# One-core transformer of ten layers: weights in one array of contiguous 1 MB slabs, and the experts' scatter in two fp32r products

**Profile.** One profiled execution on the slowest core, in us unless ns is written; L12 is line 12 of the kernel. 1 busy time (PEld: TensorE's weight loads), 2 busy tenths in 40 slices (PEclk: granted clock), 3 DMA queues, 4 the chain that ended last, 5 costly groups with the idle time before them and its releaser, 6 DMA issues.

```text
span 2253.1 us, 29020 instructions
## 1 busy us (share of the span) xinstructions
PE 2134.1 (95%) x10423; PEld 1774.9 (79%) x10423; DVE 1445.3 (64%) x1524; ACT 1212.5 (54%) x1507; POOL 41.7 (2%) x76
## 2 busy tenths in 40 slices
PE   7999995969999999999999996999999999989999
PEld 7888874758878887887788785888788799878887
DVE  5655456548898888888645566554554579585554
ACT  4444466437677767777544474544444466555443
POOL 1000001000000000000000010000000000000000
PEclk9999996869999999999999997999999999999999
DMA  9555533229999999999655551555555536405551
GB/s 274 183 178 181 175 126 108 69 80 333 342 338 338 326 341 334 338 324 348 222 187 186 186 169 56 177 190 193 168 187 186 170 115 200 154 24 183 186 187 56
DMA packets 344296, 457.07 MB, mean 203 GB/s; under 512 B 15425, under 2 KB 290222, under 8 KB 344206
## 3 DMA queue, kind: packets, MB, share of 16 engines
q1 hardware_dynamic: 343392, 455.27, 61.0%
q0 software_dynamic: 384, 0.46, 0.2%
q10 hardware_dynamic: 430, 0.15, 0.0%
HBM read 454.77 MB, written 1.05 MB: 202 GB/s over the span
## 4 chain that ended last, share of the span: by engine, by line
issue 79%; PE 16%; DVE 2%; POOL 1%; DVEq 1%; ACT 1%; POOLq 0%; ACTq 0%
PE gu L1669 2%; PE gu L1667 2%; PE gu L1668 2%; PE acc L1667 2%; PE acc L1669 2%; PE acc L1668 2%; PE acc L1734 1%; PE acc L1736 1%; PE acc L1735 1%; POOL qk_rstd L624 1%; DVE wlo L1042 0%; DVEq L1448 0%; POOL n_rstd L549 0%; DVE big L1449 0%; DVE aux L1477 0%
## 5 line engine op out<-in xcount | busy, mean ns | idle before, releaser
L1042 DVE TENSOR_TENSOR wlo<-raw,whi 128x2048 fp32r<-128x2048 f32 x437 | 1000.8, 2291 | 474.1 <-ACT whi L634 473.4
L634 ACT ACTIVATE whi<-raw 128x2048 fp32r<-128x2048 f32 x437 | 835.9, 1913 | 267.6 <-PE acc L1669 214.5
L1667 PE MATMUL gu<-whi,actA_hi 128*128 128x512 f32 x1472 | 589.1, 400 | 5.5 <-DVE actA_lo L1247 3.4
L1669 PE MATMUL gu<-whi,actA_lo 128*128 128x512 f32 x1472 | 575.0, 391 | 0.0
L1668 PE MATMUL gu<-wlo,actA_hi 128*128 128x512 f32 x1472 | 573.7, 390 | 0.0
L1667 PEld LDWEIGHTS gu<-whi,actA_hi 128*128 128x128 f32 x1472 | 277.4, 188 | 61.8 <-issue 5.4
L1669 PEld LDWEIGHTS gu<-whi,actA_lo 128*128 128x128 f32 x1472 | 277.1, 188 | 59.5
L1668 PEld LDWEIGHTS gu<-wlo,actA_hi 128*128 128x128 f32 x1472 | 277.8, 189 | 55.3 <-issue 1.7
L1667 PE MATMUL acc<-whi,hT_hi 128*128 128x512 f32 x656 | 260.3, 397 | 2.1 <-DVE hT_lo L1270 2.1
L1669 PE MATMUL acc<-whi,hT_lo 128*128 128x512 f32 x656 | 256.5, 391 | 0.0
L1668 PE MATMUL acc<-wlo,hT_hi 128*128 128x512 f32 x656 | 255.9, 390 | 0.0
(11 more groups left out here) (316 smaller groups left out, 2193.7 us busy)
## 6 DMA issues: line engine op xcount, KB each, us to landing
raw<-in_moe_w_gate SPq DMA_DIRECT2D x128, 512.0 KB, 4.7
raw<-in_moe_w_up SPq DMA_DIRECT2D x128, 512.0 KB, 5.9
raw<-in_moe_w_down SPq DMA_DIRECT2D x128, 512.0 KB, 4.8
raw<-in_ffn_w_gate SPq DMA_DIRECT2D x110, 512.0 KB, 4.0
raw<-in_ffn_w_up SPq DMA_DIRECT2D x110, 512.0 KB, 4.9
raw<-in_ffn_w_down SPq DMA_DIRECT2D x110, 512.0 KB, 4.0
raw<-in_ssm_w_in SPq DMA_DIRECT2D x48, 512.0 KB, 4.6
raw<-in_conv_w_in SPq DMA_DIRECT2D x24, 512.0 KB, 8.8
```

Source lines behind the costliest of these rows:

```text
L634: act.activation(whi[:, n0 % SPLIT], raw[:, n0 % RAW], ACT.Copy).then_inc(slab_hi, 1)
L1042: dve.tensor_tensor(wlo[:, n0 % SPLIT], raw[:, n0 % RAW], whi[:, n0 % SPLIT].bitcast(F32), ALU.subtract).then_inc(slab_split, 1)
L1667: pe.matmul(o, xh, wh, start=start, stop=False)
L1669: return pe.matmul(o, xl, wh, start=False, stop=stop)
```

**Timings so far.**

| | before |
|---|---|
| time, median of 3 runs | 2242.82 us (2242.76 to 2255.52) |
| the profiled execution's own time | 2254.79 us |
| its span in the trace | 2253.1 us |
| TensorE products busy | 2134.1 us (95%) |
| TensorE weight loads busy | 1774.9 us (79%) |
| VectorE busy | 1445.3 us (64%) |
| ScalarE busy | 1212.5 us (54%) |
| HBM read | 454.77 MB, 202 GB/s over the span |
| DMA packets | 344296, of them 290222 of 512 B to 2 KB |

**Task.**

```python
def moe_swiglu(h, router, w_gate, w_up, w_down):
...
    gates = ...                      # of the two best experts of a token, 0 for the others
    for e in range(N_EXPERTS):
        out = out + gates[:, e:e + 1] * swiglu(ht, w_gate[e], w_up[e], w_down[e])
...
def first_block(x, ...):
    for i in range(DEPTH):
        h = rmsnorm(x, norm_mix[i])
        x = x + (short_conv_mixer(h, ...) if i % 2 == 0 else mla_mixer(h, ...))
        h = rmsnorm(x, norm_ffn[i])
        x = x + (swiglu(h, ...) if i % 2 == 0 else moe_swiglu(h, ...))    # D_FF 2816, or 8 experts of 2048, top 2
```

```python
def second_block(x, ...):
    for i in range(DEPTH):
        x = x + 0.5 * swiglu_2(rms_norm(x, ffn1_norm[i]), ...)
        h = rms_norm(x, mix_norm[i])
        x = x + (moba_mixer(h, ...) if i % 2 == 0 else mamba2_mixer(h, ...))
        x = x + 0.5 * swiglu_2(rms_norm(x, ffn2_norm[i]), ...)
```

**Modification.** On the host all weights are packed into one array of slabs in the order in which the kernel uses them, 128 rows of 8 KB each, zero-filled where a slab is narrower. One transfer loads a slab, and the semaphore that announces it rises by 16 a slab and not by 32. In the experts' layer the result is kept as a rounded part (ScalarE) and a remainder (VectorE, new), and each scatter product becomes two fp32r products. All that waited for `yg` now waits for the remainder.

```diff
+WIDTHS = {"conv_in": [2048] * 12, "out": [2048] * 4, "mla_down": [1408] * 4, "mla_up": [1536] * 3 + [1024] * 4,
+          "qkv": [2048] * 12, "ssm_in": [256] + [2048] * 24, "ssm_out": [2048] * 8}
...
-        big = sb("big", [P, 12800])
+        with nc.sbuf_tensor("big", [P, 12800], F32) as big:
+            pass
+        big_r = sb("big_r", [P, 12800], F32R)
...
-        yg = area(0, D)
+        yg_hi, yg_lo = [big_r[:, D * n:D * n + D] for n in range(2)]
         pick = hT_hi[:, 2 * P:4 * P]
-        put = area(D, NT * P)
+        put = big_r[:, 2 * D:2 * D + NT * P]
         route_const, route_sel, route_cum, route_flag, rows_hi_done, rows_lo_done = [sem(n) for n in (
             "route_const", "route_sel", "route_cum", "route_flag", "rows_hi_done", "rows_lo_done")]
-        picked, gathered, xg_hi_done, xg_lo_done, yg_done, scattered = [sem(n) for n in (
-            "picked", "gathered", "xg_hi_done", "xg_lo_done", "yg_done", "scattered")]
+        picked, gathered, xg_hi_done, xg_lo_done, yg_lo_done, scattered = [sem(n) for n in (
+            "picked", "gathered", "xg_hi_done", "xg_lo_done", "yg_lo_done", "scattered")]
+        yg_hi_done = sem("yg_hi_done")
...
-            def load(s, slot, halves):
+            def load(s, slot, width):
 
                 sp.wait_ge(slab_split, s + 1)
-                for dst, src in halves(raw[:, slot]):
-                    sp.dma_start(dst, src).then_inc(raw_full[slot], 16)
-
-            def in_cols(w, c0, n, kts):
-
-                kh = (kts[0] + kts[-1] + 1) // 2 if len(kts) > 1 else None
-
-                def halves(slot):
-                    v = slot[:, 0:len(kts) * n].rearrange("p (k n) -> p k n", n=n)
-                    src = w.rearrange("(k p) n -> p k n", p=P)
-                    if kh is None:
-                        h = n // 2
-                        return [(v[:, :, 0:h], src[:, kts[0]:kts[-1] + 1, c0:c0 + h]),
-                                (v[:, :, h:n], src[:, kts[0]:kts[-1] + 1, c0 + h:c0 + n])]
-                    a0 = kh - kts[0]
-                    cols = slice(c0, c0 + n) if isinstance(c0, int) else bass.ds(c0, n)
-                    return [(v[:, 0:a0], src[:, kts[0]:kh, cols]),
-                            (v[:, a0:], src[:, kh:kts[-1] + 1, cols])]
-                return halves
+                sp.dma_start(raw[:, slot, 0:width], slab_of(s, width)).then_inc(raw_full[slot], 16)
+
+            def slab_of(s, width):
+                return a["slabs"][s if isinstance(s, int) else bass.ds(s, 1)].rearrange(
+                    "p n -> p n" if isinstance(s, int) else "o p n -> (o p) n")[:, 0:width]
 
             def ffn_loads(f):
...
-                    kind, c = ffn_kind(f, k, ex)
-                    ahead_of = c // f.C
-                    c = c % f.C + 2 * i
-
-                    def w_of(w):
-                        return w if f.experts == 1 else w[ahead_of:][bass.ds(ex, 1)].rearrange("e k n -> (e k) n")
-
-                    def halves(slot):
-                        if kind == "down":
-                            v = slot.rearrange("p (j n) -> p j n", j=2)
-                            src = w_of(f.down)[bass.ds(c * FC, FC), :].rearrange("(j p) n -> p j n", p=P)
-                            return [(v[:, j], src[:, j]) for j in (1, 0)]
-                        k0 = 0 if kind == "up_a" else 4
-                        v = slot.rearrange("p (k n) -> p k n", k=4)
-                        return [(v[:, :, h * FC:(h + 1) * FC],
-                                 w_of(w).rearrange("(k p) n -> p k n", p=P)[:, k0:k0 + 4, bass.ds(c * FC, FC)])
-                                for h, w in enumerate((f.gate, f.up))]
-                    load(f.s0 + k + 6 * i + 3 * f.C * ex, (f.s0 + k) % RAW, halves)
+                    load(f.s0 + k + 6 * i + 3 * f.C * ex, (f.s0 + k) % RAW, SLAB)
...
-                if f.kind == "conv_in":
-                    for n in range(12):
-                        c0 = (1024, 2048, 0)[n % 3] + 256 * (n // 3)
-                        load(f.s0 + n, (f.s0 + n) % RAW, in_cols(a["conv_w_in"][0], c0, 256, list(range(8))))
...
+                if f.kind == "ffn":
                     ffn_loads(f)
+                else:
+                    for n, width in enumerate(WIDTHS.get(f.kind, [])):
+                        load(f.s0 + n, (f.s0 + n) % RAW, width)
...
-                act.wait_ge(raw_full[n0 % RAW], 32 * (n0 // RAW + 1) + 32 * i + 32 * per)
+                act.wait_ge(raw_full[n0 % RAW], 16 * (n0 // RAW + 1) + 16 * i + 16 * per)
                 act.wait_ge(slab_used, n0 + 1 + RAW * i + RAW * per)
                 act.activation(whi[:, n0 % SPLIT], raw[:, n0 % RAW], ACT.Copy).then_inc(slab_hi, 1)
...
-                    act.activation(yg, acc[:, 0:2, :], ACT.Copy).then_inc(yg_done, 1)
+                    act.activation(yg_hi, acc[:, 0:2, :], ACT.Copy).then_inc(yg_hi_done, 1)
...
+                def result_lo(e):
+
+                    dve.wait_ge(yg_hi_done, e + 1)
+                    dve.tensor_tensor(yg_lo, acc[:, 0:2, :].rearrange("p b n -> p (b n)"), yg_hi.bitcast(F32),
+                                      ALU.subtract).then_inc(yg_lo_done, 1)
...
+                    if not first and k == 2:
+                        result_lo(ex - 1)
...
+                result_lo(EXPERTS - 1)
...
+                def rows_back(o, t, cs):
+                    ts = slice(t * P, (t + 1) * P)
+                    pe.matmul(o, put[:, ts], yg_hi[:, cs], start=True, stop=False)
+                    return pe.matmul(o, put[:, ts], yg_lo[:, cs], start=False, stop=True)
+
                 def scatter(n, t):
 
-                    pe.wait_ge(yg_done, n + 1)
+                    pe.wait_ge(yg_lo_done, n + 1)
                     if t:
                         pe.wait_ge(x_ready, f.x0 + 2 * n + 1)
                     for b in range(2):
-                        bs = slice(b * 512, (b + 1) * 512)
-                        ts = slice(t * P, (t + 1) * P)
-                        r = pe.matmul(acc[:, 2 + b, :], put[:, ts], yg[:, bs], start=True, stop=True)
+                        r = rows_back(acc[:, 2 + b, :], t, slice(b * 512, (b + 1) * 512))
                     r.then_inc(scattered, 1)
...
                         if c == 0 and not first:
-                            pe.wait_ge(yg_done, ex)
+                            pe.wait_ge(yg_lo_done, ex)
...
-                pe.wait_ge(yg_done, EXPERTS)
+                pe.wait_ge(yg_lo_done, EXPERTS)
                 for n in range(2):
-                    ns = slice(n * 512, (n + 1) * 512)
                     for t in range(NT):
-                        ts = slice(t * P, (t + 1) * P)
-                        r = pe.matmul(acc[:, (2, 0)[n] + t, :], put[:, ts], yg[:, ns], start=True, stop=True)
+                        r = rows_back(acc[:, (2, 0)[n] + t, :], t, slice(n * 512, (n + 1) * 512))
                     r.then_inc(scattered, 1)
...
+def slabs(v):
+
+    out = []
+
+    def rows(w, width, kts):
+
+        for c in range(0, w.shape[1], width):
+            for ks in kts:
+                block = w[P * ks[0]:P * (ks[-1] + 1), c:c + width].reshape(len(ks), P, -1)
+                out.append(block.transpose(1, 0, 2).reshape(P, -1))
+
+    def swiglu(gate, up, down):
+        chunks = gate.shape[1] // FC
+        ups, downs = [], []
+        for c in range(chunks):
+            cs = slice(c * FC, (c + 1) * FC)
+            both = np.concatenate([gate[:, cs], up[:, cs]], axis=1).reshape(2, 4, P, 2 * FC)
+            ups.append([both[h].transpose(1, 0, 2).reshape(P, -1) for h in range(2)])
+            downs.append(down[cs].reshape(2, P, D).transpose(1, 0, 2).reshape(P, -1))
+        return ups, downs
+
+    def ffn(*experts):
+        pairs = [swiglu(*e) for e in experts]
+        ups, downs = [u for p in pairs for u in p[0]], [d for p in pairs for d in p[1]]
+        out.extend(ups[0])
+        for n in range(1, len(ups)):
+            out.extend(ups[n])
+            out.append(downs[n - 1])
+        out.append(downs[-1])
+
+    halves, all_k = [[0, 1, 2, 3], [4, 5, 6, 7]], [list(range(KT))]
+    conv = v["conv_w_in"][0].reshape(D, 3, 4, 256)
+    rows(np.ascontiguousarray(conv[:, [1, 2, 0]].transpose(0, 2, 1, 3)).reshape(D, 3 * D), 256, all_k)
+    rows(v["conv_w_out"][0], 512, halves)
...
+    packed = np.zeros((len(out), P, SLAB), np.float32)
+    for n, block in enumerate(out):
+        packed[n, :, 0:block.shape[1]] = block
+    return packed
...
-    for name, value in {**inputs, **constants()}.items():
+    weights = slabs({k: np.asarray(v) for k, v in inputs.items() if k in PACKED})
+    plain = {k: v for k, v in inputs.items() if k not in PACKED}
+    for name, value in {**plain, "slabs": weights, **constants()}.items():
```

More of the change, by code:

```diff
@@ L35 @@
 F_EXPERT = 2048
+D_FF = 2816
 EXPERTS = 8
@@ L164, in __init__ @@
                     "slab", "tp", "hi", "x", "chunk", "norm")]
-                self.gate, self.up, self.down, self.C = kw.get("gate"), kw.get("up"), kw.get("down"), kw.get("C")
```

(59 more changed lines are left out.)

**Effect.** New time over old: 0.9963, so close to no change.

| | before | after |
|---|---|---|
| time, median of 20 runs each | 2245.79 us (2241.99 to 2255.52) | 2238.16 us (2235.35 to 2248.20) |
| the profiled execution's own time | 2254.79 us | 2235.53 us |

The ratio is 0.9963, 95% interval 0.9952 to 0.9975: the kernel became 0.37% faster, some 7 to 8 us. The forecast was 13.8 us, from 2242.8 to 2229 us. The time lies just inside the range of 2218 to 2239 us that went with it, but the gain is little more than half of what was summed up. The forecast had started from the 2242.8 us of three runs; against the 2245.79 us of twenty, 2229 us would be 16.8 us less, and what came is less than half of that.

What follows compares the result with a forecast made beforehand. In the experts' 563 us TensorE was taken as the limit, busy throughout, with DMA just keeping up. From 2242.8 us, 13 us for the experts and 1 us at the start were taken off: 2229 us, range 2218 to 2239.

Steps and rivals of the forecast that it cites:

- in seven experts the subtraction hides: Experts' loop: VectorE's new subtraction, about 1.28 us, costs no time, as VectorE is busy 483 of 563 us.
- The products' price: Experts' scatter: eight fp32r products, some 1.75 us, replace the plain fp32 ones; gain 1.7 to about 2 us an expert.
- The upper bound of 2 us: Scatter's gain per expert if the records' busy time, 3.75 us an expert before, is what is given back.
- The last expert: After the last of eight experts the new subtraction, about 1.28 us, is exposed.
- the 1 us of the forecast: Kernel start: ScalarE waits 1.5 us for the first slab; a quicker slab may give about 1 us.
- The supply of weights: Experts' loads: DMA busy 98% at 333 GB/s just kept up; longer contiguous runs buy headroom rather than time.
- small packets: Faster case: traffic of small packets holds TensorE back unseen, so the kernel could come near 2215 us.
- The slower end: Loads: one transfer a slab starts later or spreads worse; 2% less throughput makes experts DMA-bound, about 2255 us.
- the 13 us that the forecast expected of the experts: Eight experts: scatter gain of 13.6 to 16 us less the last exposed subtraction, net 12 to 14.5 us.

**Why the forecast of 2229 us was too low.**

**The main cause.** The change made the kernel 0.37% faster (2245.8 to 2238.2 us) because the scatter's plain fp32 products became half as long, and by no more because TensorE now waits for the remainder that VectorE computes. One expert of the loop took 75.36 us before and 74.30 us after. With the scatter's part alone it took 74.30 us and the kernel had a ratio of 0.9968 to before; with the slabs alone it took 75.36 us, ratio 1.0003. With ScalarE's copy and VectorE's subtraction of the result put ahead of the slab splits, it took 73.64 us.

**The step that failed: "in seven experts the subtraction hides".** The forecast compared VectorE's load (483 of 563 us busy) and the two slabs of distance with 1.28 us of work, and took them for enough. The subtraction itself took 1.22 us, well sized. But it is the end of a chain in program order: ScalarE's activation that follows the transposes, its rounding of a slab (1.91 us), its copy of the result (1.01 us), and on VectorE the split of a slab (2.29 us) that stands ahead of the subtraction. In one handover of the kernel after the chain runs from 629.60 us to 635.26 us, 5.66 us, while TensorE comes to the scatter at about 634.87 us, 0.44 us before it starts at 635.31 us. Before the change the scatter needed only ScalarE's copy, over at 646.49 us in one handover of that trace, and it started at 648.66 us. Moving the two results ahead of the splits took the wait away and 0.66 us off the time of an expert; over seven experts that is 4.6 us, a third of what was forecast. Over the seven handovers the exposed wait is 0.41 to 0.68 us, 0.49 us on average. The products right behind it are slow to come back to their pace: the 14 steps from one to the next from the scatter's first product on take 3.31 to 3.35 us, where they take 3.17 us without the wait. Together that is 0.62 to 0.66 us. Why the steps behind a wait are longer is not shown.

**The products' price was right.** 1.7 to 2 us had been forecast for an expert. In the timeline of the kernel before, the fp32r product ahead of two plain fp32 ones starts at 648.43 us and the second one behind them at 650.61 us. fp32r products follow one another by 0.226 to 0.227 us at full clock, so the two plain ones take 2.18 - 2 x 0.226 = 1.73 us and the four of an expert 3.46 us. The eight new ones take 8 x 0.226 = 1.81 us, a saving of 1.65 us. With the wait gone the time of an expert fell by 75.36 - 73.64 = 1.72 us. The upper bound of 2 us, from busy time, was too high, since the records of pipelined products overlap. With the products for the remainder left out too, one expert took 73.01 us; this sum gives 75.36 - (3.46 - 0.91) = 72.8 us, and the 0.2 us between them are one more step of 0.43 us in place of 0.23 us ahead of a transpose. The Trainium skill, "FP8 and Floating Point Precision", section "TensorE Precision Notes", says that true FP32 makes four passes through the array. By that rule, the trace agrees: 0.86 us against 0.226 us, 3.8 times.

**The last expert gained nothing.** The forecast took 13.6 to 16 us for eight experts and set 1.28 us against it for the last one, where the subtraction is exposed, so that expert was to give some 0.4 us. Between the two traces the experts' layer, from the end of the latent attention, became 7.4 us shorter: 0.15 us up to the first addition of an expert's result to `x`, 6.35 us over six experts, and 0.94 us from the seventh on. At the very end, from ScalarE's copy of the last result to the last pair of additions, it was 4.81 us before and 5.34 us after, a loss of 0.5 us. TensorE idles 2.37 us ahead of this scatter in place of 1.11, 1.26 us more, just what the forecast had set against it. Most of the loss is clock. The granted clock from the scatter's first product to that pair was 1.00 before and 0.66 after, and three of the seven steps between its eight products took 0.43 us in place of 0.23. With the same code and the old loads one step took 0.43 us, at a granted clock of 0.78, and the whole was 4.94 us; with the results first it was six steps, 0.54 and 5.95 us. So the change itself costs some 0.13 us there: in the run of 4.94 us the last pair came 1.14 us sooner behind the scatter's first product than before, and VectorE's four additions took 2.79 us without a gap, so the rest of the products' saving is not seen.

**The start gave less than the 1 us of the forecast.** ScalarE began its rounding 0.78 us earlier, but the first products of the first layer started at 17.85 us in place of 17.95 us: the first norm and its transposes end later than the slab. Up to the end of the first convolution the trace after was 1.3 us shorter, at a granted clock of 1.00 from 75 us on in place of 0.98. Most of that goes with the clock: at 0.98, that layer ended at 115.67 and 115.57 us with the old loads and at 115.54 us with the slabs; at 1.00, at 114.88 us with the old loads and at 114.31 to 114.41 us with the slabs. What is left for the slabs is 0.03 to 0.6 us.

**The supply of weights was judged rightly, its headroom was not.** The forecast said that larger runs would buy headroom rather than time, and that held: with a fifth of the packets and the old scatter an expert took 75.36 us as before, so small packets had not held TensorE back either. It also said that the old loads just kept up, with experts bound by DMA at 2% less. In a kernel that left the remainder and its products out, and so asked for weights faster, the old loads carried 346 GB/s at a DMA share of 1.01, and an expert took 73.00 us (one run), against 73.01 us in the same kernel with the slabs. So there was headroom of at least 3% over the 75.36 us of before, and nothing here shows where it ends. What had told the truth was that no engine waited for a transfer, which the forecast had read as well. The Trainium skill, "DMA: Bandwidth & Descriptors", section "Measured (HBM→SBUF, 128 partitions, SWDGE, issued from GpSimd)", advises to batch transfers to 1 MiB or more for at least 75% of peak, and gives 341 GB/s for 1 MB. Here, issued by SyncE with several under way (one every 1.5 us at that rate, each landing 4 us or more after its issue in the median), transfers of 512 KB carried 346 GB/s, so for this kernel it was no reason to expect time.

**The slower end** that was named, one transfer a slab starting later or spreading worse, did not happen: with the slabs alone the ratio was 1.0003, and a slab of 1 MB landed 4.8 us after its issue in the median, where the halves of the experts' and the SwiGLUs' slabs had taken 4.0 to 5.9 us.

**The sum.** Of the 13 us that the forecast expected of the experts, 7.4 us came in their layer. Of the rest about 4.6 us are the wait for the remainder, and about 0.9 us the last expert, a loss of 0.5 us in place of a gain of 0.4. Of the 1 us at the start at most 0.6 us came.

**To carry to other kernels.**

A new operation on an engine with idle time is not hidden by its length and the engine's load: follow the chain in program order, with what stands ahead of it on each engine, up to the consumer's arrival. If it arrives late, move it ahead of work that is only prefetch: here that gave 0.66 us on an expert, over half as much again as the change had given. A high DMA share (0.98 to 1.01 here) went with loads that still had headroom; in this kernel only a wait for a transfer would have said that it is a limit.

**What the runs showed of the hardware.**

The runs of one kernel spread by 13 us (2242 to 2255 us before), and one layer shows how. Windows of the latent attention, before and after (busy us (x instructions), granted clock, DMA share, GB/s):

```profile
...
370.00:390.00 20.00, 14.91 (x50) 10.24 (x50) 8.84 (x21) 6.60 (x21) 0.00 (x0) 0.50 0.00 1
390.00:410.00 20.00, 20.00 (x69) 13.01 (x68) 10.37 (x37) 6.00 (x25) 0.00 (x0) 0.59 0.00 1
...
```

```profile
...
370.00:390.00 20.00, 15.68 (x73) 10.74 (x73) 11.32 (x31) 7.80 (x26) 0.00 (x0) 0.75 0.00 1
390.00:410.00 20.00, 17.56 (x92) 13.15 (x93) 13.44 (x48) 10.24 (x36) 0.00 (x0) 0.91 0.00 1
...
```

In the 20 us ahead of these, from 350 to 370 us, TensorE's products are busy for 4.59 us before and 3.01 us after. Then the granted clock is 0.50 before, the lower of the two levels (1.2 GHz), for the whole of the next 20 us, and 0.59 on average in the 20 us behind them; after, it is 0.75 and then 0.91, so it has come back to the upper level (2.4 GHz) in the meantime. The busy time ahead does not tell the two apart: with the scatter alone it was 4.58 us, and the clock was 0.61 and then 1.00. The layer took 132.0 us up to its first addition to `x` in the trace before (and in that of the run with the results first), 121.0 to 121.1 us in the traces after, with the slabs alone, and with the rounded part alone, 121.4 us with the scatter alone, and 124.0 us with the rounded part alone and the old loads. The code up to the end of this layer is the same in the kernel after and in the one with the results first, 121.1 and 132.0 us, so this is no effect of the change, and it is larger than the change. A single time that is 10 us lower said nothing here; the time of one expert, at full clock in every run, did.
